# Two fused transformer blocks: stream loops written out, convolution taps respread, accumulator pairs alternated, convolution norm transposed before its scale and bias

### Which function is being tuned?

```python
def _diff_attention(q, k, v, lam):            # 8 heads, two components each
    s = jnp.einsum('bqhcd,bkhcd->bhcqk', qq, k).astype(jnp.float32) * scale
    p = jax.nn.softmax(s, axis=-1)
    a = p[:, :, 0] - lam * p[:, :, 1]
    return jnp.einsum('bhqk,bkhe->bqhe', a.astype(v.dtype), v)

def _conformer_conv(a, b, w_dw, b_dw, ln_g, ln_b, w_pw2):
    u = a * jax.nn.sigmoid(b)
    y = depthwise_conv(u, w_dw) + b_dw        # 31 taps, 512 channels
    y = jax.nn.silu(_layernorm(y, ln_g, ln_b))
    return y @ w_pw2

def _mix(...):
    y = jnp.concatenate([y_att * silu(g_att), y_pool * silu(g_pool), y_conv * silu(g_conv)], -1)
    return y @ w_out

for l in range(2):
    hx = _rmsnorm(x, norm_g[l]) * (1.0 + scale) + shift       # hc of the context likewise
    q, k, v, g_att, u_pool, g_pool, a_conv, b_conv, g_conv = split(hx @ w_in[l])
    if l == 0: ctx = ctx + gate_c * _mix(context ...)
    x = x + gate * _mix(tokens ...)
return _rmsnorm(x, final_g)
```

### What does the change do?

The loops over head pairs (SP, PE, ACT, DVE) are written out. The 124 taps of a stage's convolution, two per granule and one channel group per head pair before, start at granule 25 of the first 32 and follow a list of one or two per granule. Stage `x0` uses the accumulator pairs in the other order (`FLIP`), so its first chunk doesn't go to the pair that `c0` used last, nor `c1`'s to that of `x0`; the last residual of a stage is computed two granules later in the next one, the others one granule later. In the tail, the convolution's result is transposed at granule 3 instead of 4; the norm is transposed back (granule 7 instead of 8) before scale, bias and SiLU, which now work with a channel on each partition, so that ScalarE forms the sigmoid with scale and bias as its operands, and the two broadcast loads of them fall away.

```diff
+TAP_START = 25
+TAP_RATE = [2] * (32 - TAP_START + SGP) + [2, 2, 1, 2, 2, 1, 2, 1] * 6
+TAP_LIST = [(p, k) for p in range(4) for k in range(TAPS2)]
+TAP_SLOTS = [TAP_LIST[sum(TAP_RATE[:i]):sum(TAP_RATE[:i + 1])] for i in range(len(TAP_RATE))]
...
+        FLIP = (0, 1, 0, 0)
...
-                with sp.Fori(0, HP) as p:
+                for p in range(HP):
...
-                    pe.wait_ge(*ST[s - 1].at("res", 2 * NT * (NCH - 1) + NT) if c == 0 else ST[s - 1].at("res", 2 * NT * (NCH - 1)))
+                    pe.wait_ge(*ST[s - 1].at("res", 2 * NT * (NCH - 2 + c) + NT))
...
-                    products(pe, q, n, c % 2, 2 * g, a_hi, a_lo, g == 0, g == 7)
+                    products(pe, q, n, (c + flip) % 2, 2 * g, a_hi, a_lo, g == 0, g == 7)
...
-                with pe.Fori(2, HP) as p:
+                for p in range(2, HP):
                     iteration(p, 2)
...
-                    if n == 4:
+                    if n == 3:
 
                         pe.wait_ge(*S.at("conv", 4))
...
                         last.then_inc(S["cb_ps"], 1)
+                    if n == 4:
                         t_probs(p, 0)
                     if n == 6:
                         scores(p, 1)
+                    if n == 7:
+                        pe.wait_ge(*S.at("ln_n", 1))
+                        for j in range(4):
+                            for m in range(NT):
+                                last = pe.transpose(acc[1 - flip][j // 2][:, (2 * (j % 2) + m) * P:(2 * (j % 2) + m + 1) * P],
+                                                    tcy[:, m, j * P:(j + 1) * P], ident[:, :])
+                        last.then_inc(S["cT_ps"], 1)
                     if n == 8:
                         pv(p, 0)
-                        pe.wait_ge(*S.at("ln_y", 1))
...
                     if n == 15:
                         pe.wait_ge(*S.at("gc_r", 2))
-                        pe.wait_ge(*S.at("cT_sb", 2))
+                        pe.wait_ge(*S.at("ln_y", 1))
...
-                    if n == 7:
-                        act.wait_ge(*S.at("ln_n", 1))
-                        act.activation(lnsig[:, :, :], tcy[:, :, :], ACT.Sigmoid).then_inc(S["ln_sig"], 1)
                     if n == 8:
                         exps(p, 1)
                     if n == 9:
                         act.wait_ge(*S.at("cT_ps", 1))
                         for j in range(2):
-                            act.activation(cT[:, 2 * j:2 * j + 2, :], pair_of(acc[1][j], 0), ACT.Copy).then_inc(S["cT_sb"], 1)
+                            act.activation(cT[:, 2 * j:2 * j + 2, :], pair_of(pair[1][j], 0), ACT.Copy).then_inc(S["cT_sb"], 1)
+                        act.wait_ge(*S.at("cT_sb", 2))
+                        for j in range(4):
+                            g, b = LNG + 4 * l + j, LNB + 4 * l + j
+                            i = act.activation(lnsig[:, j], cT[:, j], ACT.Sigmoid, scale=cols_b[:, g:g + 1], bias=cols_b[:, b:b + 1])
+                        i.then_inc(S["ln_sig"], 1)
...
-                    if s == 1 and n == 1:
+                    if s == 1 and n == 3:
                         last_stage_end()
...
+                    if n >= TAP_START:
+                        taps(n - TAP_START)
...
-                        taps(p, n)
+                        taps(32 - TAP_START + SGP * p + n)
...
-                        for m in range(NT):
-                            step.link(dve.tensor_tensor(tcy[:, m], tcy[:, m], lng[:, :], ALU.mult))
...
+                    if n == 10:
+                        dve.wait_ge(*S.at("cT_sb", 2))
+                        for j in range(4):
+                            g, b = LNG + 4 * l + j, LNB + 4 * l + j
+                            i = dve.tensor_scalar(cz[:, j], cT[:, j], cols_b[:, g:g + 1], cols_b[:, b:b + 1], ALU.mult, ALU.add)
+                            step.link(i) if j < 3 else i.then_inc(S["ln_z"], 1)
+                    if n == 11:
+                        dve.wait_ge(*S.at("ln_sig", 1))
                         step.wait(dve)
...
+                        dve.tensor_tensor(cT[:, :, :], cz[:, :, :], lnsig[:, :, :], ALU.mult).then_inc(S["ln_y"], 1)
...
-                        if n == out_end(c) + 2:
+                        if n == out_end(c) + 3:
                             residual(c)
```

More of the change, by code:

```diff
@@ L258, in build_program @@
         tcy = at("tcy", rt + 41 * H, [P, NT, CH])
-        lnsig = at("lnsig", rt + 25 * H, [P, NT, CH])
+        cz = at("cz", rt + 41 * H, [P, 4, T])
+        lnsig = at("lnsig", rt + 25 * H, [P, 4, T])
         cT = at("cT", rt + 16 * H, [P, 4, T])
-        lng = at("lng", rt + 8 * H, [P, CH])
-        lnb = at("lnb", rt + 12 * H, [P, CH])
         wpw = [at(f"wpw{i}", r, [P, 4, CH]) for i, r in enumerate((regH, regU))]
@@ L739, in _ @@
         def _(pe):
-            pe.wait_ge(rows_in, 208)
+            pe.wait_ge(rows_in, 240)
             pe.wait_ge(const_in, 16)
             pe.transpose(X[0][:, 0:P], rows_a[:, :], ident[:, :]).then_inc(colsT, 1)
-            pe.transpose(X[1][:, 0:96], rows_b[0:96, :], ident[0:96, 0:96])
+            pe.transpose(X[1][:, 0:COLS_B], rows_b[0:COLS_B, :], ident[0:COLS_B, 0:COLS_B])
             pe.transpose(X[1][:, P:P + 2 * LAYERS * KT], rows_m[:, :], ident[0:2 * LAYERS * KT, 0:2 * LAYERS * KT]).then_inc(colsT, 1)
@@ L1084, in stream @@
                 S = ST[s]
+                flip = FLIP[s]
                 nk = 2 if s == 0 else 4
@@ L1219, in iteration @@
                             pe.wait_ge(*S.at("ev_dve", STRAIGHT + 2 * p + (c - 1)))
-                        products(pe, q, n, c, 2 * g, a_hi, a_lo, g == 0, g == 7)
+                        products(pe, q, n, (c + flip) % 2, 2 * g, a_hi, a_lo, g == 0, g == 7)
                 iteration(0, 0)
                 iteration(1, 1)
-                with pe.Fori(2, HP) as p:
+                for p in range(2, HP):
                     iteration(p, 2)
@@ L1278, in stream @@
                             pe.wait_ge(*S.at("ev_dve", EV - 1))
-                        products(pe, q, n, 0, 2 * n, a_hi, a_lo, n == 0, n == 7)
+                        products(pe, q, n, flip, 2 * n, a_hi, a_lo, n == 0, n == 7)
                         continue
@@ L1296, in stream @@
                         pe.wait_ge(*S.at("yc_lo", 1))
-                    products(pe, q, n, (c + 1) % 2, 2 * j, b_hi, b_lo, j == 0, j == 7)
+                    products(pe, q, n, (c + 1 + flip) % 2, 2 * j, b_hi, b_lo, j == 0, j == 7)
             for s in range(len(STREAMS)):
@@ L1545, in stream @@
                 S = ST[s]
+                pair = [acc[(i + FLIP[s]) % 2] for i in range(2)]
                 nk = 2 if s == 0 else 4
@@ L1595, in vg_read @@
                     for m in range(NT):
-                        act.activation(vg[:, m, 256:512], acc[1][m][:, 256:512], ACT.Sigmoid).then_inc(S["vsig"], 1)
+                        act.activation(vg[:, m, 256:512], pair[1][m][:, 256:512], ACT.Sigmoid).then_inc(S["vsig"], 1)
                     dst = vc[:, 1, ds(256 * p, 256)] if s == 0 else vg[:, 1, 0:256]
-                    act.activation(dst, acc[1][1][:, 0:256], ACT.Copy).then_inc(S["ev_act"], 1)
+                    act.activation(dst, pair[1][1][:, 0:256], ACT.Copy).then_inc(S["ev_act"], 1)
                 q = QA(s)
@@ L1627, in stream @@
                         done(1)
-                        act.activation(stg[:, 1], acc[0][1][:, :], ACT.Copy).then_inc(S["ev_act"], 1)
+                        act.activation(stg[:, 1], pair[0][1][:, :], ACT.Copy).then_inc(S["ev_act"], 1)
                     if n == 18:
                         done(2)
-                        act.activation(stg2[:, 0], acc[1][0][:, :], ACT.Sigmoid)
-                        act.activation(stg2[:, 1], acc[1][1][:, :], ACT.Sigmoid).then_inc(S["ev_act"], 1)
+                        act.activation(stg2[:, 0], pair[1][0][:, :], ACT.Sigmoid)
+                        act.activation(stg2[:, 1], pair[1][1][:, :], ACT.Sigmoid).then_inc(S["ev_act"], 1)
                     if n == 24:
@@ L1679, in iteration @@
                             act.wait_ge(*S.at("qkT_ps", 2 * p))
-                            act.activation(qk2[:, 1], acc[0][1][:, :], ACT.Copy).then_inc(S["ev_act"], 1)
+                            act.activation(qk2[:, 1], pair[0][1][:, :], ACT.Copy).then_inc(S["ev_act"], 1)
                         if n == 15:
@@ L1687, in stream @@
                 iteration(1, 1)
-                with act.Fori(2, HP) as p:
+                for p in range(2, HP):
                     iteration(p, 2)
@@ L1712, in stream @@
                         for j in range(2):
-                            act.activation(cT[:, 2 * j:2 * j + 2, :], pair_of(acc[1][j], 0), ACT.Copy).then_inc(S["cT_sb"], 1)
+                            act.activation(cT[:, 2 * j:2 * j + 2, :], pair_of(pair[1][j], 0), ACT.Copy).then_inc(S["cT_sb"], 1)
[4 more added lines that the diff above has]
+                        i.then_inc(S["ln_sig"], 1)
                     if n == 10:
```

(69 more changed lines are left out.)

19 lines of the change are left out of this document (7 added, 12 removed).

### Where does the old version spend its time?

The page is one execution under the profiler, slowest core; times in us unless marked ns, Lnnn a source line. Parts: engine busy times, 40 slices in busy tenths (PEclk is TensorE's granted clock), DMA queues, the critical chain, the costliest instruction groups (busy, mean ns, idle before and its releaser), DMA issues.

```text
span 2647.9 us, 32924 instructions
## 1 busy us (share of the span) xinstructions
PE 2587.5 (98%) x12453; PEld 2051.7 (77%) x12453; DVE 1708.6 (65%) x2479; ACT 1266.6 (48%) x1738; POOL 103.5 (4%) x148
## 2 busy tenths in 40 slices
PE   7999999999999999999999999999999999999997
PEld 5777777777777777788888877888778788887876
DVE  5565555654654444457588867488984765789855
ACT  4454444544534333345455654446554454455543
POOL 0000000000000000010200000020000000200000
PEclk9999999999999999999999999999999999999999
DMA  7876776786776777875664456654446666544444
GB/s 244 281 251 224 251 260 227 241 282 213 256 257 221 274 270 278 286 264 191 222 194 159 159 189 237 223 188 149 145 148 223 240 193 205 180 159 143 154 175 148
DMA packets 350379, 569.55 MB, mean 215 GB/s; under 512 B 18096, under 2 KB 202832, under 8 KB 346272
## 3 DMA queue, kind: packets, MB, share of 16 engines
q1 hardware_dynamic: 343248, 531.48, 58.8%
q0 software_dynamic: 6992, 36.18, 4.0%
HBM read 559.17 MB, written 8.42 MB: 214 GB/s over the span
## 4 chain that ended last, share of the span: by engine, by line
PE 85%; DVE 7%; issue 4%; DMA 2%; ACT 1%; DVEq 1%; SPq 0%; POOL 0%; ACTq 0%
PE acc L448 25%; PE acc L450 24%; PE acc L449 24%; PE aux L909 4%; DVE w_lo L436 2%; PE aux L1149 1%; DVE cacc L2265 1%; DMA raw<-in_w_o 1%; DVE sm L2197 1%; PE aux L1124 1%; PE aux L1267 1%; DMA xr_s<-x_mid 1%; PE aux L773 1%; ACT w_hi L428 0%; PE aux L1035 0%
## 5 line engine op out<-in xcount | busy, mean ns | idle before, releaser
L436 DVE TENSOR_TENSOR w_lo<-raw,w_hi 128x1024 fp32r<-128x1024 f32 x808 | 993.0, 1233 | 757.5 <-ACT w_hi L428 756.2
L428 ACT ACTIVATE w_hi<-raw 128x1024 fp32r<-128x1024 f32 x808 | 848.2, 1059 | 936.9 <-PE acc L450 916.7
L448 PE MATMUL acc<-w_hi,h_hi 128*128 128x512 f32 x2240 | 896.6, 400 | 9.3 <-DVE w_lo L436 5.3
L450 PE MATMUL acc<-w_hi,h_lo 128*128 128x512 f32 x2240 | 873.3, 390 | 0.0
L449 PE MATMUL acc<-w_lo,h_hi 128*128 128x512 f32 x2240 | 873.3, 390 | 0.0
L448 PEld LDWEIGHTS acc<-w_hi,h_hi 128*128 128x128 f32 x2240 | 420.7, 188 | 154.7 <-issue 55.1
L450 PEld LDWEIGHTS acc<-w_hi,h_lo 128*128 128x128 f32 x2240 | 420.6, 188 | 90.4
L449 PEld LDWEIGHTS acc<-w_lo,h_hi 128*128 128x128 f32 x2240 | 421.3, 188 | 81.3
L448 PE MATMUL acc<-w_hi,u_hi 128*128 128x512 f32 x800 | 319.7, 400 | 9.6 <-DVE w_lo L436 7.2
L450 PE MATMUL acc<-w_hi,u_lo 128*128 128x512 f32 x800 | 312.1, 390 | 0.0
L449 PE MATMUL acc<-w_lo,u_hi 128*128 128x512 f32 x800 | 312.0, 390 | 0.0
(11 more groups left out here) (346 smaller groups left out, 1853.3 us busy)
## 6 DMA issues: line engine op xcount, KB each, us to landing
raw<-in_w_in SPq DMA_DIRECT2D x632, 512.0 KB, 4.5
raw<-in_w_mod SPq DMA_DIRECT2D x192, 512.0 KB, 4.5
raw<-in_w_out SPq DMA_DIRECT2D x96, 512.0 KB, 4.7
raw<-in_w_rnn_out SPq DMA_DIRECT2D x32, 512.0 KB, 5.9
raw<-in_w_o SPq DMA_DIRECT2D x32, 512.0 KB, 5.4
raw<-in_w_attn_out SPq DMA_DIRECT2D x16, 512.0 KB, 5.8
xr_s<-x_mid POOLq DMA_DIRECT2D x4, 1024.0 KB, 13.0
xo<-x_mid POOLq DMA_DIRECT2D x4, 1024.0 KB, 8.3
```

The costliest lines, as they stand in the source:

```text
L428: act.activation(w_hi[:, n % NSPLIT], raw[:, slot, (n % 2) * SK:(n % 2) * SK + SK], ACT.Copy).then_inc(hi_ready, 1)
L436: dve.tensor_tensor(w_lo[:, n % NSPLIT], raw[:, slot, (n % 2) * SK:(n % 2) * SK + SK], w_hi[:, n % NSPLIT].bitcast(F32), ALU.subtract).the ...
L448: pe.matmul(acc[pair][m][:, :], a_hi[:, k0 + k, tok], w_hi[:, s, k], start=b, stop=False)
L450: last = pe.matmul(acc[pair][m][:, :], a_lo[:, k0 + k, tok], w_hi[:, s, k], start=False, stop=e)
```

### How long did it take before?

| what | us |
|---|---|
| median of three runs (2647.68 to 2650.29) | 2649.69 |
| profiled execution, own time | 2649.69 |
| its span in the trace | 2647.9 |
| TensorE (PE) busy | 2587.5 (98%) |
| VectorE (DVE) busy | 1708.6 (65%) |
| ScalarE (ACT) busy | 1266.6 (48%) |
| one convolution tap on DVE (line 2265), mean of 360 | 0.503 |
| split on DVE (line 436), mean of 808 | 1.233 |

### What was expected?

TensorE, busy 2587.5 of 2647.9 us, was taken as the bound; head pairs 6, tails 8, boundaries 4 and clock 2 us sum to 20, so 2649.7 becomes 2630 us, 8 times in 10 between 2620 and 2641.

### Faster or slower?

The edit saved 1.3% of the run time.

The changed kernel takes 2614.68 us (median of four runs, 2613.98 to 2615.67) against 2649.91 us before: ratio 0.9868, 95% interval 0.9855 to 0.988. That is 35.2 us less, outside the forecast range of 2620 to 2641.

The account below looks back on a forecast made before the run.

Parts of the forecast that it names:

- Only what TensorE idles, and what a lowered clock costs, can be won: Second block: gain limited to TensorE's idle time plus lowered-clock cost; VectorE work removed counts only where TensorE waits for it.
- The tails give 8 us, and the clock 2: Stream tails: sigmoid after transposes and exponentials saves some 3 us per token stream, 2 in first context stream; clock 2 us.
- ScalarE's wait of 3.33 us for the norm's sigmoid holds the exponentials: Stream tail: ScalarE sits 3.33 us before the sigmoid, delaying exponentials; TensorE waits up to 3.7 us ahead of line 1149.
- The lowered clock costs 5.4 us, of which 2 go: Granted clock of 0.94 over 31 us and 0.90 over 35 us costs 1.9 and 3.5 us; 2 us counted as won.
- Five taps fewer per pair give 6 us in the head pairs: Later head pairs: five taps fewer, about 0.5 us each, let VectorE get ahead; 3 us per token stream, 6 us.
- The boundaries between stages give 4 us, by a free accumulator pair: Stage boundaries: TensorE idles 2.75 and 3.23 us; the other accumulator pair is free at once, so 4 us go.
- The other side: the earlier transposes catch VectorE unfinished: Transposes at granules 3 and 7 still wait, written-out code adds 3 us per stream: about 2657 us; chance of slower 0.03.

### Why the forecast had the direction and not the size

The main cause of the 35.2 us: the convolution norm is transposed back before its scale, bias and SiLU. Put alone into the kernel before, this took 2631.88 us against 2650.94, 19.1 us, with the three tails (up to the first product of their ninth granule of weights) as short as in the changed kernel: 84.27 against 84.23 us, 103.72 before. The written-out loops alone took 8.8 us off (2642.17). By the lengths of the stretches with each put back, the lighter taps are worth 2.6 us in the head pairs, and the alternating accumulator pairs together with the later last residual 3.8 us at the stage ends. Some 2.5 us at the stage ends were not isolated.

The forecast was 2630 us and the measured time 2614.68. In the steps below a granule is one piece of the weight stream with its 12 products on TensorE, a head pair 16 granules, and a tail the last 40 of a stage; `x0` and `x1` are the two token streams. Step by step:

- *Only what TensorE idles, and what a lowered clock costs, can be won.* This failed in part. Idle time fell by 25.8 us, busy time by 9.9 us with the same 12453 matmuls, and by the estimate below the clock accounts for 4.3 of these. The rest is time of waits that the trace counts as busy. In head pair 2 of `x0` the stretch became 2.45 us shorter (57.15 to 54.70) where only 1.84 us had been idle, with two waits in it: about 0.3 us per wait. Two records fit that: the last 128-column transpose before a wait has a record of 0.27 us though eight of them take 0.87 us in the chain of waits, so its tail covers the start of the wait; and the first product after one takes 0.50 us instead of 0.39. With 20 waits fewer of TensorE's products (4 instead of 24) that makes about 6 us, an estimate.
- *The tails give 8 us, and the clock 2.* This is the term that was mis-sized most: the two together gave 19.5 us. The three tails had idled 13.1 us, and all of it went, with the clock's loss and what the waits hid. The forecast let the copy of the transposed norm be waited for still. After the change that wait is not there, because the transposes stand ahead of a granule's products and of the product of probabilities and values, which cover the copy; with the transposes put behind that product, the wait of 1.2 us returned in each tail (3.5 us), the tails became 4.75 us longer, and the kernel took 2619.8 us.
- *ScalarE's wait of 3.33 us for the norm's sigmoid holds the exponentials.* Incomplete. After that sigmoid ScalarE waited 1.70 us more for VectorE's maxima, which stood behind scale, bias and the SiLU product (3.9 us). Moving maxima and exponentials ahead of them in both queues, and nothing else, changed nothing (2650.48 against 2649.85 us): the wait of 3.7 us went and one of 3.5 us came at the split of the granule before. Between the normalisation and that product VectorE had too much to do in one order as in the other. The change takes scale, bias and SiLU out of this stretch, since after it only the convolution's pointwise product, at granule 15 of the tail, needs them.
- *The lowered clock costs 5.4 us, of which 2 go.* All of it went, and it was less, 4.3 us. Before, the granted clock stood at its lower level (0.50, 1.2 GHz) for 3.3 us in the tail of `x0` and 6.7 us in that of `x1`; in the windows over them (length; busy time of TensorE, its weight loads, VectorE, ScalarE and GpSimd; granted clock, DMA share and GB/s) TensorE was busy for 3.30 and 5.25 us:

```profile
1988.10:1991.40 3.30, 3.30 (x18) 3.30 (x17) 2.86 (x6) 0.33 (x1) 0.00 (x0) 0.50 0.31 100
2527.40:2534.10 6.70, 5.25 (x24) 5.09 (x24) 4.08 (x8) 2.30 (x6) 0.15 (x1) 0.50 0.63 211
```

  At the full clock the same work would take half as long, so 4.3 us were lost; this is an estimate. Each stretch begins near the end of a wait of 3.7 us, 0.5 us behind it in `x0` and 1.5 us ahead of it in `x1`; with the norm alone reordered there is neither such a wait nor such a stretch in the tails. The Trainium skill ("TensorE: Matmul & The Clock Gate", section "What's actually happening") says that the slow clock is the default state and activity releases it. The trace agrees: once the waits of 3.7 us are gone, the granted clock is 1.00 in every window from 50 us on up to TensorE's last product, and falls behind it.
- *Five taps fewer per pair give 6 us in the head pairs.* Size and cause both off: 10.5 us, of which the written-out code alone gave 8.0. In the loop VectorE stood idle 15.3 us between a tap and the one that depends on it; written out, the taps' idle time is 6.5 us in all instead of 20.2, at the same 0.50 us for a tap.
- *The boundaries between stages give 4 us, by a free accumulator pair.* The size came out for the pairs, and in part by luck. The idle time that the forecast read there (2.75 and 3.23 us) comes from a wait of 1.4 us each for the pair and one of 1.7 and 1.8 us for a split that stood behind 2.6 us of VectorE's residual. With the pairs' old order and the last residual in its old place the two waits of 1.4 us came back, and the stage ends were 3.8 us longer. The waits of 1.7 and 1.8 us are 0.7 us each after the change; with them another 2.5 us came at the stage ends, which the forecast did not have.
- *The other side: the earlier transposes catch VectorE unfinished.* It did not happen. VectorE begins the norm's statistics 13.8 us after the first product of `x0`'s tail, before (1971.00, the product at 1957.25) and after (1958.80, the product at 1945.04), and TensorE waits for neither transpose. The 2657 us given for this case also counted more than it could: 14.7 us of tails as not won, where the forecast had put 10 us there with the clock. Nor did the written-out code cost 3 us more in each stream: alone it took 8.8 us off.

Together the forecast summed 20 us where 35.2 were measured (35.7 by the spans of the traces). The tails with the clock make up 9.5 us of the difference, the head pairs 4.5 and the stage ends 2.2, less 0.6 by which the first block ended later.

### What carries over to other kernels?

Here the idle time read from the trace was less than the waits cost: the three tails idled 13.1 us and became 19.5 us shorter. So add an estimate of what a wait hides in overlapping records, and of what the clock loses next to it. When an engine in a serial chain has more work than its stretch has time, reordering its queue may only move the wait (from 3.7 us at one product to 3.5 us at another here); moving an operation to where its result is first needed removed it. A matrix transpose that feeds a later product can go ahead of a per-channel scale and bias, which then become operands with one value per partition.

### What did the runs show that was not expected?

Inside the loop over head pairs, where the taps' addresses are formed from the loop's index, VectorE stood idle about 0.18 us ahead of a tap that depends on the one before it. One row of the timeline before shows it (1857.30, the second tap of a granule), and the like stands 26 times in the two looped pairs of `x0`; with the loops written out these waits are gone:

```profile
1857.30 0.49 DVE L2265 SCALAR_TENSOR_TENSOR cacc<-upad,wdw,cacc  x1 [0.19 <-DVE cacc L2265]
```

The clock doesn't fall behind every wait of one length. With VectorE's maxima and ScalarE's exponentials moved ahead of the norm's scale, bias and sigmoid and nothing else changed, TensorE waits 3.47 and 3.48 us at the same place in the tails of the two token streams and is equally busy around it (the second number of each row), yet the granted clock (the number after the five busy times) falls in the second alone:

```profile
1950.00:2000.00 50.00, 45.35 (x238) 36.87 (x237) 37.25 (x64) 34.09 (x59) 2.12 (x4) 1.00 0.50 163
2500.00:2550.00 50.00, 45.35 (x236) 37.68 (x235) 32.14 (x52) 29.30 (x53) 2.35 (x4) 0.97 0.41 135
```

And with the loops alone written out it fell to 0.51 over 3.4 us (2050.5 to 2053.9) right behind a wait of 2.03 us near the end of `x0`. The ten runs of the kernel with the queue order alone lay between 2646.69 and 2652.80 us, and their times go with the mean granted clock on record for each: 0.997 in the two shortest, 0.995 in the two longest. The changed kernel's four lay between 2613.98 and 2615.67 us, all at 0.998. That the clock causes this scatter was not tested.

A tap's mean time rose from 0.503 to 0.533 us with the change, though the median stayed at about 0.48. Of the 360 taps timed on their line, 30 take more than 0.6 us (17 before), and in both kernels every one of them overlaps an operation of GpSimd. Since the taps now start at granule 25, two of them in each full stage fall beside its longest ones: a tap took 2.32 us next to a GpSimd operation of 2.16 us that began at 1306.45 us. TensorE doesn't wait there.
